# Reordering DMA issues and one small transpose in a fused retention and gated-MLP kernel

### What is the reference?

```python
# layer 0, retention mixer, 4 heads, chunks of 128 tokens
h = x @ w_in                                   # q, k, v, gate
q, k = _rotary(q, pos), _rotary(k, pos) * dk**-0.5     # needs cos and sin of pos
scores = einsum('bihd,bjhd->bhij', q, k) * decay
o = scores @ v + (q @ s0) * cross;  s = gamma**L * s0 + k_dec.T @ v
y = (silu(g) * group_norm(o)) @ w_out
x1 = _layer_norm(ALPHA * x + y)                # prompt tokens and sample tokens
# layer 1
u, v, g = split(x1 @ w_in2, 3);  u = gelu(u);  v = layer_norm(gelu(v))
y = (u * (ws @ v + b) * silu(g)) @ w_out2
x2 = _layer_norm(ALPHA * x1 + y)
```

### What does the change do?

The issue of cos and sin of unit n+1 moves from chunk 2 to chunk 0 of unit n's turn, ahead of the state load there. The load of XT block 3 moves from chunk 2 of n = 1 to chunk 0 of n = 2, and slabs 3, 4 and 5 each go two chunks later (g = 6, 7, 8 instead of 4, 5, 6). In the out-projection stage each reload of `gTi` is issued ahead of the store of x1 instead of behind it; the last two gated stores and the loads of the spatial weights move a tile or two later. The transpose of `xsb` moves from tile 14 to tile 15, and ScalarE makes `xsb` ahead of, instead of behind, that tile's x1 cast. No arithmetic and no byte moved changes.

```diff
--- before.py
+++ after.py
@@ -601,7 +601,7 @@
                 if tc == 10:
                     pe.wait_ge(strn_dve, strn_no[('g', 3)] + 1)
                     sample_out(0, gTs, 12, SPOS)
-                if tc == 14:
+                if tc == 15:
                     take(('strn', 'x', 0), Z)
                     pe.wait_ge(sxb_act, 1)
                     transposes(Z, xsb, 8, NS, strn_full)
@@ -808,14 +808,14 @@
             for tc in range(4, 16):
                 if tc == 4:
                     sample_half(3)
+                if tc == 13:
+                    act.wait_ge(sln_dve, 1)
+                    act.activation(xsb[:], Rs[:], AF.Copy).then_inc(sxb_act, 1)
                 x1_bf16(tc - 1)
                 if tc == 5:
                     sample_normal(3)
                 if tc == 10:
                     sample_out_half(0)
-                if tc == 13:
-                    act.wait_ge(sln_dve, 1)
-                    act.activation(xsb[:], Rs[:], AF.Copy).then_inc(sxb_act, 1)
                 x1_T(tc - 2)
             x1_bf16(15)
             for hf in range(2):
@@ -1314,10 +1314,10 @@
                         pool.wait_ge(sc_ld, 80)
                     if g == 0:
                         pool.wait_ge(cs2_ld, 64)
-                    if n == 1 and c in (0, 2):
-                        load_x(2 + c // 2)
-                    if n == 2 and c < 3:
-                        load_slab(3 + c)
+                    if n in (1, 2) and c == 0:
+                        load_x(n + 1)
+                    if g in (6, 7, 8):
+                        load_slab(g - 3)
                     if c == (2 if n == NU - 1 else 3) and n % 4 == 3:
                         load_slab(3 * (n // 4 + 2))
                     if c == 1 and n % 4 == 0 and n > 0:
@@ -1495,20 +1495,20 @@
                         sp.wait_ge(po_full, 4 * (NU - 1))
                         load_R(2)
                         load_R(3)
+                    if c == 0 and n + 1 < NU:
+                        load_cs(n + 1)
                     load_state(g + 3)
                     if g > 1:
                         store_gated(g - 2)
                     if g % 16 == 15:
                         sp.wait_ge(s_dve, g + 1)
                         sp.dma_start(out=do['sp'][g // 16].rearrange("(dt p) e -> p dt e", p=128), in_=S32[g // 16][:]).then_inc(sp_st, 16)
-                    if c == 2 and n + 1 < NU:
-                        load_cs(n + 1)
                     if n == NU - 1 and c == 0:
                         for tc in range(3):
                             load_gated(tc)
                     if n == NU and c > 0:
+                        load_gated(c + 2)
                         store_R(c - 1)
-                        load_gated(c + 2)
             load_R(4)
             for tc in range(4, 16):
                 if tc < 15:
@@ -1516,11 +1516,12 @@
                 if tc == 8:
                     sp.wait_ge(sgt_pool, 4)
                     sp.dma_start(out=Rs[:], in_=di['xs']).then_inc(xs_ld, 16)
+                load_gated(tc + 2)
                 store_R(tc - 1)
-                load_gated(tc + 2)
-                if tc == 4:
+                if tc == 5:
                     store_gated(NG - 2)
                     store_gated(NG - 1)
+                if tc == 6:
                     sp.wait_ge(po_full, NG)
                     sp.dma_start(out=wsTf[:], in_=v3(di['wsT'], 8)).then_inc(set_ld, 16)
                     sp.dma_start(out=bsb[:], in_=v3(di['bsp'][0, :].partition_broadcast(128), 8)).then_inc(set_ld, 16)
```

### What did one profiled run look like?

The page is one execution under the profiler, slowest core; times in us unless marked ns, Lnnn a source line. Parts: engine busy times, 40 slices in busy tenths (PEclk is TensorE's granted clock), DMA queues, the critical chain, the costliest instruction groups (busy, mean ns, idle before and its releaser), DMA issues.

```text
span 1163.5 us, 20793 instructions; the slowest of 8 cores (1147.9 to 1163.5 us)
## 1 busy us (share of the span) xinstructions
PE 1090.7 (94%) x5866; PEld 498.2 (43%) x5866; DVE 778.9 (67%) x1191; ACT 455.8 (39%) x665; POOL 523.1 (45%) x708
## 2 busy tenths in 40 slices
PE   3977999999999999999989899999999999999996
PEld 1333444444444444444434344444444444444443
DVE  1445677677777667767767875755567759755687
ACT  0543565655555555554422243333310233333200
POOL 4254656766576657664422210533332107543322
PEclk9998999999999999999999899999999999999998
DMA  9999686658766686579796559733335533822232
GB/s 152 211 211 210 199 230 192 199 168 210 211 205 181 190 223 184 187 215 246 244 273 188 163 116 176 162 67 70 70 71 177 135 73 63 191 56 58 74 110 110
DMA packets 72285, 188.28 MB, mean 162 GB/s; under 512 B 7104, under 2 KB 15648, under 8 KB 65728
## 3 DMA queue, kind: packets, MB, share of 16 engines
q1 hardware_dynamic: 46272, 98.73, 28.4%
q0 software_dynamic: 8496, 54.66, 27.2%
q10 hardware_dynamic: 17408, 33.56, 7.6%
HBM read 180.57 MB, written 61.01 MB: 208 GB/s over the span
## 4 chain that ended last, share of the span: by engine, by line
PE 76%; DMA 8%; DVE 5%; issue 4%; POOL 3%; ACT 2%; SPq 1%; DVEq 0%; POOLq 0%; ACTq 0%
PE ps L666 18%; PE ps L543 15%; PE ps L637 8%; PE ps L424 8%; PE ps L436 7%; PE ps L426 7%; DMA sb_XT<-xT 3%; DMA sb_sinb<-sinT 2%; PE ps L473 2%; PE ps L507 2%; PE ps L468 1%; PE ps L407 1%; PE ps L648 1%; DMA sb_gTi<-gscr 1%; PE ps L460 1%
## 5 line engine op out<-in xcount | busy, mean ns | idle before, releaser
L666 PE MATMUL ps<-sb_XT,sb_slab 128*128 128x512 bf16 x1024 | 230.8, 379 | 1.3 <-DVE sb_tanh L1195 1.3
L666 PEld LDWEIGHTS ps<-sb_XT,sb_slab 128*128 128x128 bf16 x1024 | 97.7, 98 | 108.9 <-issue 1.7
L1402 POOL TENSOR_TENSOR sb_YT<-sb_gelu,sb_mixt 128x512 bf16<-128x512 f32 x64 | 81.3, 1270 | 134.2 <-DVE sb_mixt L1184 134.2
L424 PE MATMUL ps<-sb_XT,sb_slab 128*128 128x512 bf16 x512 | 122.5, 383 | 16.5 <-DMA sb_XT<-xT 15.1
L426 PE MATMUL ps<-sb_slab,sb_XT 128*128 128x512 bf16 x512 | 125.1, 390 | 4.4 <-DMA sb_slab<-w 4.4
L543 PE MATMUL ps<-sb_slab,sb_gTi 128*128 128x512 bf16 x512 | 117.7, 388 | 5.6 <-DMA sb_gTi<-gscr 5.6
L436 PE MATMUL ps<-sb_slab,sb_XT 128*128 128x512 bf16 x512 | 120.9, 379 | 0.0
L1283 POOL TENSOR_TENSOR sb_gt<-sb_on,sb_sg 128x512 bf16<-128x512 f32 x64 | 81.3, 1270 | 72.9 <-ACT sb_on L731 61.6
L637 PE MATMUL ps<-sb_slab,sb_XT 128*128 128x512 bf16 x512 | 111.3, 379 | 0.0
L543 PE MATMUL ps<-sb_slab,sb_YT 128*128 128x512 bf16 x512 | 111.2, 379 | 0.0
L725 ACT ACTIVATE sb_s1b<-sb_stu 128x1024 bf16<-128x1024 f32 x64 | 67.6, 1056 | 92.7 <-DVE sb_stu L927 92.7
(11 more groups left out here) (155 smaller groups left out, 1801.3 us busy)
## 6 DMA issues: line engine op xcount, KB each, us to landing
sb_slab<-w POOLq DMA_DIRECT2D x47, 1024.0 KB, 12.6
sb_stu<-st SPq DMA_DIRECT2D x64, 512.0 KB, 5.1
ss<-sb_stu ACTq DMA_DIRECT2D x64, 512.0 KB, 6.0
gscr<-sb_gTo SPq DMA_DIRECT2D x64, 128.0 KB, 5.0
sb_gTi<-gscr SPq DMA_DIRECT2D x16, 512.0 KB, 6.6
sb_R<-x SPq DMA_DIRECT2D x16, 512.0 KB, 7.9
x1scr<-sb_R SPq DMA_DIRECT2D x16, 512.0 KB, 3.9
sb_R<-x1scr SPq DMA_DIRECT2D x16, 512.0 KB, 4.3
```

Of the source, the lines that this page charges most:

```text
L424: ins = pe.matmul(pt, col[s % 6][:, i, k, :], XT[:, b, k, :], start=(k == 0), stop=(k == 7))
L666: ins = pe.matmul(pt, col[sl % 6][:, t, k, :], XT[:, 2 * hf + bl, k, :], start=(k == 0), stop=(k == 7))
L1402: pool.tensor_tensor(YT[:, 4 * u[1] + u[2], 512 * u[3]:512 * u[3] + 512], gelu[q % 3][:], mixt[q % 2][:], ALU.mult).then_inc(yt_pool, 1)
```

### How long did it take before?

| what | value |
|---|---|
| timed, median of three | 1172.01 us |
| profiled execution | 1165.47 us |
| span of the slowest core (core 1); cores | 1163.5 us; 1147.9 to 1163.5 us |
| TensorE matmul busy | 1090.7 us (94%) |
| VectorE / GpSimd / ScalarE busy | 778.9 (67%) / 523.1 (45%) / 455.8 us (39%) |
| chain that ended last, by engine | TensorE 76%, DMA 8%, VectorE 5%, issue 4%, GpSimd 3% |
| mean granted clock of TensorE, cores | 0.984 to 0.994 |
| DMA, mean busy share from 44 to 74 / 74 to 95 / 95 to 125 us, core 1 | 0.94 / 1.03 / 0.87 |

### Faster or slower?

The edit saved 1.1% of the run time.

The changed kernel takes 1156.74 us (median) where the kernel before takes 1171.99 us on the same chip. The ratio is 0.9888, with a 95% interval of 0.9854 to 0.9923; 1.1% of 1172 is 13 us. The profiled execution took 1156.3 us.

A forecast was written before the change was run, and what follows sets the result against it. TensorE was taken to bound the kernel, only its idle time being winnable: 5 us at the start, 5 for gTi, 4 for xsb and about 1 of clock, 15 us off 1172, giving 1157 us, range 1148 to 1168.

The forecast's parts named there:

- Reloads: Out projection: gTi reloads behind the x1 store cost 5.6 us; issued ahead they should cost nearly nothing, 5 us gained.
- about 1 us of clock: TensorE behind the shorter waits: about 1 us of the gain comes from less time at the lower clock.
- The xsb transpose: Out projection: one tile later xsb is ready; 4 of 6.8 us counted, as VectorE and the last flush may wait.
- The start: Unit 2's sin slice, issued two chunks earlier, should be in time; about 5 us on cores setting the end, not 12.9.
- later slabs would relieve the late sample states too: Start, core 3: a late sample state idles TensorE 3.8 us; later slabs relieve it, but the same bytes precede unit 4.
- The strongest way to the other side: Start: XT block 3 or slabs 3 or 4 become unit 3 or 4's wait; with no later gain, near 1180 us.

### Why the prediction held, and where its terms were off

The main cause of the gain is that the reloads of the gated output (gTi) come in time in the out projection. The reload edits by themselves (the reload issued ahead of the store of x1, the last gated stores and the spatial weights issued later) took the kernel to 1161.14 us, 0.9940 of the kernel before, which is 7 us of the 13. They shortened the stretch from the first out projection to the sample rows' residual from 112.9 to 105.8 us and took TensorE's wait for gTi from 4.7 us to nothing on the mean of the cores. The rest comes from the start of the kernel, some 4 to 5 us, and the move of the xsb transpose gave almost nothing. The forecast was 1157 us and the measured time 1156.74 us; two terms of the sum were about right, one was far too large, and the reason given for one was incomplete. That 1157 was hit so closely is partly luck: the sum had 15 us, the terms as measured give about 12, and the 1172 us from which it was taken off lie 3 us above the 1168.85 us that 19 runs of the kernel before have as their median.

- **Reloads, forecast at 5 us and about 1 us of clock: the size was right (7 us), the reason only half of it.** The prediction said that a reload issued ahead of the store of x1 "should cost nearly nothing". With only this order the kernel took 1170.78 us where the kernel before takes 1172.17 on that chip, ratio 0.9988 (0.9936 to 1.0040), and TensorE still waited 3.9 us for gTi. The prediction did not speak of the other half of that edit, the last gated stores and the spatial weights, which move one and two tiles later. Moved alone they gave 1170.46 us, ratio 0.9969 (0.9912 to 1.0026), and 3.2 us of waiting. One SyncE queue issues everything in program order, so the reload for tile 6 has to pass the x1 store, and the reload for tile 7 has to pass two gated stores that wait for VectorE and the spatial weights. Freeing one reload leaves the other late: with the order alone all eight cores wait at tile 7, with the later loads alone all eight at tile 6. By the stretch from the first out projection to the sample rows' residual the halves give 0.8 and 2.5 us and both together 7.1 us; the times of the halves are too scattered to confirm this split. In the changed kernel 0.6 us of waiting are left on the mean of the cores, for the reload of tile 9.

- **The xsb transpose (the transposed sample rows of x1), forecast at 4 of 6.8 us: it gave 0.5 to 0.8.** This is the term that was mis-sized. The prediction named the mechanism, that VectorE loses the time in which it caught up and the last flush (the transpose of an x1 tile) waits instead, but took only part of the gain away for it. VectorE is the engine that paces that end. With the transpose put back the kernel took 1154.22 us, no slower than with it moved; TensorE waited 4.6 us for xsb and 0.4 us for the last casts, where the changed kernel has no xsb wait and 5.0 us for the casts. The clock followed the wait: 32 matmuls had taken 9.27 us behind the old wait (granted clock 0.77 from 664 to 674 us, core 1), and the lower clock appears again behind the new one (granted 0.93 from 665 to 690 us, core 1). When 5.5 us of statistics were left out of VectorE's work there, the kernel took 1148.74 us, both waits were gone, and the stretch from the sample rows' residual to the first u projection of layer 1 fell from 95.7 to 89.1 us. The trace of before had this to read: from the sample residual at 641.25 us VectorE's rows follow each other with no gap over 0.54 us for 30 us, until VectorE for once waits 1.90 us for the TensorE that had stood still for xsb:

```profile
673.48 0.69 DVE L995 SCALAR_TENSOR_TENSOR sb_R<-sb_R,ps 128x512 f32<-128x512 f32 x1 [1.90 <-PE ps L543]
```

- **The start, forecast at 5 us on the cores that set the end: about right.** With the start edits undone and the rest kept the kernel took 1159.63 us, ratio 0.9920 where the changed kernel has 0.9888, which is 4 us; without the xsb move the same comparison gives 5 us (0.9940 and 0.9898). One core of the kernel before stood 12.9 us because its sin slice landed 26.51 us after its issue. The prediction did not count on that much, since the other cores showed no such wait. Five profiles have cos and sin in the old place. Two cores of one of them ran at a lower granted clock in this part (last section) and are left out. Of the other 38 cores, seven waited 8 us or more for the sin slice, up to 18.0 us. Of 24 cores with the new place none did. The out projection began on the mean of the cores at 522.6 us with the old place and 519.6 with the new. The last core to begin, which is the one that counts, began on the mean of the profiles at 528.6 us with the old place and 523.7 with the new: 4.9 us.

- **Said wrongly there: that later slabs would relieve the late sample states too.** They did not. In the changed kernel TensorE of six of the eight cores still waits 3.4 to 5.8 us for one; before, six waited 3.2 to 5.0 us. The chain that ended last, core 1 of the changed kernel (start, us, what):

```profile
94.40 28.73 DMA sb_stu<-st
```

A state issued while slabs 3 to 5 (issued at 88.86, 96.31 and 104.08) are under way takes 28.73 us to land, against a median of 5.7 us for the states of that core. The bytes of the start still have to pass; the change chose better which transfer is late, and a late state costs some 5 us where a late sin slice cost up to 18. The Trainium skill says in "DMA: Bandwidth & Descriptors", section "Issuing engines are not separate DMA queues", that transfers of all issuing engines run on the same 16 DMA engines and interleave. The trace agrees: from 74 to 125 us the DMA share of that core is 1.01 to 1.02, and a load on SyncE's queue is slow while GpSimd's slabs move.

- **The strongest way to the other side, that XT block 3 or a slab becomes the new wait, did not come.** Between 50 and 200 us no core of the changed kernel has TensorE waiting for a slab or for XT.

Parts that were not tried: cos and sin ahead without the deferred slabs, and the deferred slabs without cos and sin ahead. Which of the two removes the sin wait stays open.

### What carries over to other kernels?

A queue that issues in program order holds back everything behind its slowest wait. When a reload is late, look at all that stands ahead of it over two or three iterations, bulk loads and stores with waits of their own included, and move all of it: here the two halves of the reorder gave 0.8 and 2.5 us of their stretch, and both together 7.1. Before counting a removed wait as gain, ask whether another engine runs without gaps across it; if so, the wait only moves, and work taken off that engine is what pays (6.6 us here for 5.5 us of VectorE).

### What was not expected of the hardware?

In the run with the reload order alone, cores 2 and 3 had a granted clock of 0.81 from 44 to 160 us, and core 2 had it on to 180 us, though TensorE was busy all that time (35.00 of 35 us from 125 to 160 us) and matmuls that take 379 ns elsewhere took 436 ns. Their out projections began at 531.5 and 533.5 us, with no wait for a sin slice or state to account for it. Cores 0 and 1 of the same die had 0.97 in that stretch, and no other profile of this study shows it: there every core has 0.96 or more from 44 to 200 us. It lies between the engine's two levels of 1.2 and 2.4 GHz. The Trainium skill, "TensorE: Matmul & The Clock Gate", section "Seeing it yourself", tells of a limit that takes a whole die to 13/16 of the clock, which is 0.81; the level agrees, but here it held two cores of four. It is not rare: over the whole run these two cores have a mean of 0.966, and in ten of the 19 timed runs of the kernel before on that chip two neighbouring cores, or more than one such pair, have 0.96 to 0.97. None of the 33 timed runs of kernels with both halves of the reload edits shows it on one pair alone, but most of these ran on another chip, where the kernel before shows it in only four of 19. Its cause stays open.
